# Out-projection in two phases in the last head pair of each layer, and the residual's addition on GpSimd

## The chip, the core and the metric

The kernel runs on one core of a Trainium2 chip. The metric is device time in microseconds (us) of one launch. The engines in the text: PE is TensorE (matmul), ACT is ScalarE, DVE is VectorE, Pool is GpSimd, SP issues DMAs. Each works through its own queue in order, and they wait for one another through semaphores.

## What is computed

Two layers over 1024 tokens of width 1024, in float32. Layer 0 has stick-breaking attention with 16 heads, layer 1 has differential attention with 8 heads. Each layer is:

```python
h = rms_norm(x, g_pre[i]) * (1.0 + scale) + shift
u = h @ w_in[i]
mix_in, z = u[..., :3 * BRANCH_WIDTH], u[..., 3 * BRANCH_WIDTH:]
y = attention(mix_in)                      # layer 0 or layer 1
y = (y * jax.nn.silu(z)) @ w_out[i]        # the out-projection
x = x + gate * rms_norm(y, g_post[i])      # the residual's addition
```

`shift`, `scale` and `gate` come from a projection of the conditioning vector (`ada` in the code).

## The kernel before

**Precision by splitting.** Each large matmul is done as three: an operand is split into a high part (fp32r, a copy on ACT) and a low part (the difference, a subtraction on DVE or Pool), and high x high, high x low and low x high are summed in PSUM. So a group of `GROUP` = 24 matmuls of 128x512 (`MULS` = 3 for each of `KT` = 8 blocks of 128 rows) gives one half (512 columns) of a 128-row tile.

**Stages.** After a prologue, each layer goes through 8 head pairs (in layer 0, two heads of 64; in layer 1, one head with its two maps). In a pair, all engines walk through steps: 20 in the last pair of layer 0 (16 in the others), 11 in layer 1. A step `s` scores one query tile (in layer 1 two maps, `score(p, s, 0)` and `score(p, s, 1)`), and some steps later the tile is transposed (`turn`) and weighted with the values (`values`). Between the attention's matmuls PE does a share of the next pair's in-projection (`proj.multiply`).

**The last pair of a layer** has no next pair. There PE first ends its own gate projection z, `LAST_Z`, and then does the first half of the out-projection instead (class `OutProjection`): token tiles `t` = 0 to 3 of `AHEAD` = 4, each in two halves `h`, 192 matmuls in all, cut into steps by the table `MULTIPLY`. They wait for:
- the weights' high parts (`weights_hi` on ACT, L848) and low parts (`weights_lo` on DVE, L853), in steps given by `OUT_HI_AT` and `OUT_LO_AT`. The raw weights are loaded over `h`'s low part as the z projection frees it;
- the split of y: `split_hi` on ACT (L884) and `split_lo` on DVE (L890). Rows 0 to 6 of y come from earlier pairs, row 7 from this one. So only tile 0 is split early, rows 0 to 6 (`early_split_hi`, L870, and `early_split_lo`, L876, in step `EARLY_AT`), and its first 42 matmuls (`EARLY`) come ahead of the rest; tiles 1 to 3 are split and multiplied whole, once row 7 is there;
- the two PSUM banks `bank[h]`: before the next tile's products they are copied to SBUF (`parked`) by `keep` on ACT (L935).

**After the last pair** comes a block `project_out`, behind a barrier of all engines. PE multiplies tiles 4 to 7 (`multiply(j)`, L2217), 48 matmuls each, and ACT and DVE finish the tiles `n` = 0 to 7 (a parked one and a fresh one by turns): sum of squares on ACT (L2103), statistics and scaling on DVE (L2165), then `add(dve, n)` (L2061), the residual's addition, and SP stores the tile. In layer 0, ACT and DVE normalise the result for the next layer (`renormalise`) and PE turns it (L2230, from `xn`).

In layer 0, `scan` (L1379) runs on DVE and `weigh` (L1516) on Pool. The heads' outputs are joined by `other_part` on ACT (L1290) and `add_parts` on DVE (L1402, L1405). `values_hi` and `values_lo` (L1303, L1457) split the values, and `z_gate` (L1295, L1412) does the SiLU of z. In layer 1, `add_bias` (L1881), `exponentials` (L1720), `scale_second` (L1728), `combine` (L1908) are the softmax, DVE and ACT by turns, and Pool's `norm_output` ends each group.

Of the kernel before, what the change touches and what calls it, by code (L numbers as in the profile page):

```python
# [803 lines left out]
class OutProjection:  # L804
# [3 lines left out]
    def __init__(self, nc, m, sb, layer, order, before=None):  # L808
# [6 lines left out]
        self.bank = m["pm"][6:8]  # L815

        if before:
# [38 lines left out]
    def products(self, t, h):  # L856
        return done(2 * (NT * self.layer + t) + h)

    def splits(self, t):
        return done(NT * self.layer + t)  # L860

    def rows(self, t):

        return slice(0 if t else KT - 1, KT)

    def early_split_hi(self, act, pack):

        act.wait_ge(pack.lo_done, done(4 * PAIRS - 1))
        ks = slice(0, KT - 1)
        self.nc.scalar.activation(self.y_hi[0][:, ks, :], self.m["y"][:, ks, self.tokens(0)],  # L870
                                  ACT.Copy).then_inc(self.early_hi, 1)

    def early_split_lo(self, dve):
        dve.wait_ge(self.early_hi, self.layer + 1)
        ks = slice(0, KT - 1)
        self.nc.vector.tensor_tensor(self.y_lo[0][:, ks, :], self.m["y"][:, ks, self.tokens(0)],  # L876
                                     self.y_hi[0][:, ks, :].bitcast(F32), ALU.subtract).then_inc(self.early_lo, 1)

    def split_hi(self, act, t):

        if t >= 2:
            act.wait_ge(self.product, self.products(t - 2, 1))
        ks = self.rows(t)
        self.nc.scalar.activation(self.y_hi[t % 2][:, ks, :], self.m["y"][:, ks, self.tokens(t)],  # L884
                                  ACT.Copy).then_inc(self.hi_done, 1)

    def split_lo(self, dve, t):
        dve.wait_ge(self.hi_done, self.splits(t))
        ks = self.rows(t)
# [4 lines left out]

    def multiply(self, pe, first, last, proj):

        L = KT - 1
        for n in range(first, last):
            if n < self.EARLY:
                lo = n >= 4 * L  # L900
                t, (h, i) = 0, divmod(n - 4 * L if lo else n, L if lo else 2 * L)
                k, part = (i, 1) if lo else (i // 2, (0, 2)[i % 2])
                begin, end = n in (0, 2 * L), False
                if n < 2 * L and i % 2 == 0:
# [3 lines left out]
                if begin:
                    pe.wait_ge(self.early_lo, self.layer + 1)
                    pe.wait_ge(proj.sz_done, done(2 * (PAIRS - 1) + h))  # L910
            elif n < 2 * GROUP:
                t, (h, part) = 0, divmod(n - self.EARLY, MULS)
                k, begin, end = L, False, part == MULS - 1
# [1349 lines left out]
```

## Time and profile before

| | us |
|---|---|
| median of 3 runs | 1513.88 |
| lowest, highest | 1512.8, 1515.83 |
| the profiled execution's own time | 1515.0 |
| its span in the profile | 1513.2 |

| stretch | us from the span's start |
|---|---|
| last pair of layer 0, from its step 4 | 657.3 to 757.9 |
| `project_out` of layer 0, first to last multiply | 762.1 to 811.4 |
| last pair of layer 1, from its step 2 | 1365.4 to 1456.1 |
| `project_out` of layer 1, first to last multiply | 1459.6 to 1505.9 |
| end | 1513.2 |

The profile shows one execution. Matmul ends in it are modelled and overlap, so the distance between starts is the pace, not the duration. The granted clock is a share of 2.4 GHz: 0.5 is the lower level, 1.2 GHz, and 1.00 the upper.

### The profile page before, as it was taken

The numbers are of one execution on the slowest core, as the hardware profiler recorded it, in microseconds if no ns is written. First come the engines' busy times: TensorE is split into PE (matmuls) and PEld (weight loads), VectorE is DVE, ScalarE is ACT, GpSimd is POOL, SyncE is SP. The second block draws the span as 40 slices with busy tenths as digits, with TensorE's granted clock in tenths as the row PEclk, the third lists the DMA queues.
The fourth block names the chain that finished last, engine by engine and source line by source line (L and its number), as shares of the span: only waits on it lengthen the run. The fifth ranks groups of instructions, "written<-read, shape, count | busy, mean of one in ns | idle before, by whom it ended". The sixth has DMA issues, their size and how long they took to land. (4 is left out here: it accounts for less than half of the span.)

```text
span 1513.2 us, 23339 instructions
## 1 busy us (share of the span) xinstructions
PE 1389.8 (92%) x7206; PEld 1142.9 (76%) x7206; DVE 1005.7 (66%) x1829; ACT 903.6 (60%) x1760; POOL 307.7 (20%) x248
## 2 busy tenths in 40 slices
PE   6889999999999999977986999999999999996998
PEld 3568788787878787765875788787878888884776
DVE  4557878787878787976457565656565656657426
ACT  3556666566656565762345466757676757666432
POOL 2012322232323232321000113222222222120000
PEclk8989999999999999987997999999999999997999
DMA  9111112121212121220034100011100010111014
GB/s 342 38 35 57 56 57 56 52 59 49 62 49 62 42 69 34 77 98 28 21 126 139 42 29 29 28 35 30 32 28 28 28 39 28 30 57 69 1 70 166
DMA packets 88589, 89.87 MB, mean 59 GB/s; under 512 B 3065, under 2 KB 68834, under 8 KB 88546
## 3 DMA queue, kind: packets, MB, share of 16 engines
q1 hardware_dynamic: 88256, 89.15, 18.7%
q8 instruction: 24, 0.39, 0.1%
q10 hardware_dynamic: 290, 0.18, 0.1%
q14 instruction: 19, 0.16, 0.0%
HBM read 80.92 MB, written 8.40 MB: 59 GB/s over the span
## 5 line engine op out<-in xcount | busy, mean ns | idle before, releaser
L701 PE MATMUL bank<-h_hi,w_hi 128*128 128x512 f32 x976 | 397.2, 407 | 10.6 <-DVE h_lo L610 5.5
L701 PE MATMUL bank<-h_hi,w_lo 128*128 128x512 f32 x976 | 392.6, 402 | 0.0
L701 PE MATMUL bank<-h_lo,w_hi 128*128 128x512 f32 x976 | 390.6, 400 | 0.0
L1516 POOL TENSOR_TENSOR sa<-sa,keep 128x128 f32<-128x128 f32 (+7 forms) x128 | 171.9, 1345 | 473.9 <-DVE keep L1379 473.9
L701 PEld LDWEIGHTS bank<-h_hi,w_hi 128*128 128x128 f32 x976 | 185.9, 190 | 42.7 <-issue 13.1
L701 PEld LDWEIGHTS bank<-h_hi,w_lo 128*128 128x128 f32 x976 | 185.3, 190 | 34.4
L701 PEld LDWEIGHTS bank<-h_lo,w_hi 128*128 128x128 f32 x976 | 185.5, 190 | 30.9
L1379 DVE TENSOR_TENSOR_SCAN keep<-keep 128x128 f32<-128x128 f32 (+7 forms) x128 | 175.4, 1371 | 16.2 <-ACT keep L1269 15.0
L671 POOL TENSOR_TENSOR w_lo<-w_raw,w_hi 128x1024 fp32r<-128x1024 f32 x31 | 74.0, 2387 | 338.7 <-ACT w_hi L665 338.7
L1268 ACT ACTIVATE sa<-bank 128x512 f32<-128x512 f32 (+2 forms) x192 | 94.3, 491 | 77.9 <-PE bank L1158 34.7
L1281 ACT ACTIVATE wt_hi<-bank 128x512 fp32r<-128x512 f32 (+2 forms) x192 | 87.6, 490 | 64.6 <-PE bank L1172 60.4
L1388 DVE TENSOR_TENSOR wt_lo<-bank,wt_hi 128x512 fp32r<-128x512 f32 (+2 forms) x192 | 98.4, 540 | 12.0 <-ACT wt_hi L1281 11.0
L1917 DVE TENSOR_TENSOR wt_lo<-bank,wt_hi 128x512 fp32r<-128x512 f32 (+2 forms) x96 | 50.5, 554 | 83.9 <-ACT wt_hi L1743 82.8
L1172 PE MATMUL bank<-ident,sa 128*128 128x128 f32 x576 | 88.1, 281 | 10.0 <-DVE wt_lo L1388 6.5
L1269 ACT ACTIVATE keep<-bank 128x512 f32<-128x512 f32 (+2 forms) x192 | 95.0, 495 | 0.0
L1881 DVE CUSTOM_DVE_ANT_0 b<-bank,bias 128x512 f32<-128x512 f32 (+2 forms) x96 | 51.0, 557 | 65.2 <-PE bank L1633 64.9
L1720 ACT ACTIVATE b<-b,stat 128x128 f32<-128x128 f32 (+3 forms) x64 | 49.7, 776 | 67.9 <-DVE stat L1890 38.4
L1190 PE MATMUL bank<-wt_hi,v 128*128 128x256 f32 x320 | 79.1, 280 | 8.5 <-DVE wt_lo L1388 8.5
L1632 PE MATMUL bank<-k_hi,q 128*128 128x512 f32 (+2 forms) x192 | 71.7, 374 | 13.8 <-DVE stat L1881 13.2
L1172 PEld LDWEIGHTS bank<-ident,sa 128*128 128x128 f32 x576 | 67.4, 143 | 21.7 <-issue 7.7
L1290 ACT ACTIVATE o_part<-bank 64x256 f32<-64x256 f32 x64 | 24.2, 378 | 96.1 <-PE bank L1190 96.1
L1728 ACT ACTIVATE b<-b,stat 128x128 f32<-128x128 f32 (+3 forms) x64 | 49.5, 774 | 51.5 <-DVE stat L1901 51.4
(220 smaller groups left out, 2904.2 us busy)
## 6 DMA issues: line engine op xcount, KB each, us to landing
w_raw<-in_w_in_dram SPq DMA_DIRECT2D x63, 512.0 KB, 4.0
ada_slice<-in_w_ada_dram SPq DMA_DIRECT2D x64, 256.0 KB, 2.7
p_ada<-in_w_ada_dram SPq DMA_DIRECT2D x8, 1024.0 KB, 13.2
wo_raw<-in_w_out_dram SPq DMA_DIRECT2D x8, 1024.0 KB, 4.9
p_x<-in_x_dram SPq DMA_DIRECT2D x8, 512.0 KB, 8.0
o_x<-in_x_dram SPq DMA_DIRECT2D x8, 512.0 KB, 4.0
x_between<-o_res SPq DMA_DIRECT2D x8, 512.0 KB, 2.8
o_x<-x_between SPq DMA_DIRECT2D x8, 512.0 KB, 4.0
```

Of the source, the lines that this page charges most:

```text
L671: engine.tensor_tensor(self.m["w_lo"][s][:, :, :], self.m["w_raw"][s][:, :, :], self.m["w_hi"][s][:, :, :].bitcast(F32), ALU.subtract).the ...
L701: mm = nc.tensor.matmul(self.bank[half][:, :], w[:, k, :], h[:, k, half * HALF:(half + 1) * HALF], start=(i == 0), stop=(i == GROUP - 1))
L1172: mm = nc.tensor.transpose(T[b % 2][:, j * P:(j + 1) * P], a[:, at:at + P], m["ident"][:, :])
L1190: mm = nc.tensor.matmul(O[:, c0:GW], m["v"][h][:, j, :], w[:, j, c0:GW], start=(j == 0 and w is m["wt_hi"]), stop=(j == tiles - 1 and w is ...
L1268: nc.scalar.activation(m["sa"][ring(t)][:, at:at + w], L[ch % 3][:, 0:w], ACT.Sigmoid, scale=SCALE)
L1269: nc.scalar.activation(m["keep"][KEEP[t]][:, at:at + w], L[ch % 3][:, 0:w], ACT.Sigmoid, scale=-SCALE).then_inc(gates, 1)
L1281: nc.scalar.activation(dst, T[b % 2][:, 0:w].rearrange("p (j q) -> p j q", q=P), ACT.Copy).then_inc(hi_done, 1)
L1379: nc.vector.tensor_tensor_scan(keep, keep, keep, 1.0, ALU.mult, ALU.bypass).then_inc(scanned, 1)
L1388: nc.vector.tensor_tensor(m["wt_lo"][:, js, c0:c0 + P], T[b % 2][:, 0:w].rearrange("p (j q) -> p j q", q=P), m["wt_hi"][:, js, c0:c0 + P]. ...
L1516: nc.gpsimd.tensor_tensor(a[:, at:S], a[:, at:S], m["keep"][KEEP[t]][:, at + 1:S + 1], ALU.mult).then_inc(weighted, 1)
L1632: nc.tensor.matmul(bank[:, 0:w], qs, m["k_hi"][n][:, k0:k0 + w], start=True, stop=False)
L1881: nc.vector.tensor_tensor_reduce(out=x[:, at:at + w], in0=L[ch % 3][:, 0:w], in1=m["bias"][:, at:at + w], scale=1.0, scalar=-3e38, op0=ALU ...
```

## The change

Six edits.

1. **All four tiles are begun early.** For each tile 0 to 3, rows 0 to 6 are split (now four pairs of `early_split_hi` / `early_split_lo`, in steps 4, 5, 7, 9 in layer 0 and 4, 5, 6, 7 in layer 1) and multiplied: 140 of the 192 matmuls, the first phase. Tiles 0 and 1 leave out their high x low part there (28 matmuls each), tiles 2 and 3 have it (42 each). The result goes to `parked` through ACT (`early_keep`).
2. **The second phase**, 52 matmuls, does row 7 of all four tiles, in the order 2, 3, 0, 1, and the missing high x low part of tiles 0 and 1. DVE adds it to `parked` from PSUM (`keep(dve, ...)`, eight additions of 128x512), where ACT's copy stood. In layer 1, tiles 1 and 3 use two banks of the scores there. The same number of matmuls is done as before.
3. **Weights and z.** In layer 0 the z projection ends in step 2, not 3 (16 matmuls a step, not 12), and its gating with it. The weights' high parts are made in three steps with 2, 4 and 2 blocks, not in four with 2 each, in both layers.
4. **In layer 1** the first out-projection matmuls of step 4 stand behind `turn`, and no longer ahead of `score(p, 4, 1)`.
5. **Tile 4** is split in step 18 (layer 0), not in the last step 19.
6. **The residual's addition** of tiles 0 to 6 is on Pool in both layers; the last tile's stays on DVE and also waits for Pool's.

The core of the diff:

```diff
+    HI, LO = 2 * (KT - 1), KT - 1
+    EARLY = 2 * (2 * HI + 2 * (HI + LO))
+    ALL = EARLY + 2 * (2 * MULS + 2 * (LO + MULS))
+    SECOND = (2, 3, 0, 1)
-    def early_split_hi(self, act, pack):
-        act.wait_ge(pack.lo_done, done(4 * PAIRS - 1))
+    def early_split_hi(self, act, t, pack):
+        if t == 0:
+            act.wait_ge(pack.lo_done, done(4 * PAIRS - 1))
+        elif t >= 2:
+            act.wait_ge(self.early_product, self.early(t - 2, 1))
...
+    def early_split_lo(self, dve, t, pack):
+        if t == 0:
+            dve.wait_ge(pack.hi_done, done(6 * PAIRS - 1))
+        dve.wait_ge(self.early_hi, AHEAD * self.layer + t + 1)
...
+    def late_bank(self, t):
+        return self.m["pm"][0:2] if self.layer and t % 2 else self.bank
...
+    def early_keep(self, act, t, h):
+        act.wait_ge(self.early_product, self.early(t, h if t < AHEAD - 1 else 1))
+        self.nc.scalar.activation(self.parked[t][:, h * HALF:(h + 1) * HALF], self.bank[h][:, :],
+                                  ACT.Copy).then_inc(self.early_kept, 1)
+    def keep(self, dve, t, h):
+        dve.wait_ge(self.product, self.products(t, h))
+        dve.wait_ge(self.early_kept, self.early(t, h))
+        parked = self.parked[t][:, h * HALF:(h + 1) * HALF]
+        self.nc.vector.tensor_tensor(parked, self.late_bank(t)[h][:, :], parked, ALU.add).then_inc(self.kept, 1)
...
-    LAST_Z = shares(2 * GROUP, [1] * 4 + [0] * (STEPS - 4))
-    LAST_Z_AT = [[0, 1] if s == 3 else [] for s in range(STEPS)]
+    LAST_Z = shares(2 * GROUP, [1] * 3 + [0] * (STEPS - 3))
+    LAST_Z_AT = [[0, 1] if s == 2 else [] for s in range(STEPS)]
-    OUT_HI_AT = {2 + k // 2: (k, k + 1) for k in range(0, KT, 2)}
-    EARLY_AT = 4
+    OUT_HI_AT = {2: (0, 1), 3: (2, 3, 4, 5), 4: (6, 7)}
+    EARLY_AT = {4: 0, 5: 1, 7: 2, 9: 3}
-    MULTIPLY = (shares(OutProjection.EARLY, [0] * 5 + [3, 3, 3, 3, 6]) +
...
+    MULTIPLY = shares(outp.EARLY, [0] * 5 + [2, 2, 2, 2, 3, 3, 3, 3])
+    MULTIPLY += [... shares(outp.ALL - outp.EARLY, [6, 6, 8, 8, 8, 8, 8])]
-    AHEAD_AT = [{10: (0, 1), 12: (2,), 14: (3,), STEPS - 1: (AHEAD,)}.get(s, ()) for s in range(STEPS)]
+    AHEAD_AT = [{12: (2, 3), 14: (0,), 16: (1,), 18: (AHEAD,)}.get(s, ()) for s in range(STEPS)]
...
-    MULTIPLY = (shares(OutProjection.EARLY, [0] * 4 + [5, 8, 8]) +
...
+    EARLY_AT = {4: 0, 5: 1, 6: 2, 7: 3}
+    MULTIPLY = shares(outp.EARLY, [0] * 4 + [14, 28, 28, 42, 28])
+    MULTIPLY += [... shares(outp.ALL - outp.EARLY, [24, 28])]
...
-                dve.wait_ge(scaled, 2 * (BEFORE + n) + 2)
-                add(dve, n)
+                if n == NT - 1:
+                    dve.wait_ge(scaled, 2 * (BEFORE + n) + 2)
+                    dve.wait_ge(added, BEFORE + n)
+                    add(dve, n)
...
+        @block.gpsimd
+        def _(pool):
+            for n in range(NT - 1):
+                pool.wait_ge(scaled, 2 * (BEFORE + n) + 2)
+                add(pool, n)
```

What the change moves, at three places. ACT in the last pair of layer 0, from the weights of step 2 to the values of step 4. `sa` and `keep` are the sigmoids of the step's scores, `y` the sigmoid of z, `wo_hi` two blocks of weights, `v` the values. Before:

```order
L848 ACTIVATE wo_hi<-wo_raw 128x1024 [waits o_w_loaded0] x2
L1268 ACTIVATE sa_87<-bank 128x512 [waits s_weighted,s_turned,s_logits]
...
L1290 ACTIVATE o_part<-bank 64x256 [waits s_summed,s_o_done]
...
L1295 ACTIVATE y<-bank 128x512 [waits s_group_done] x2
L848 ACTIVATE wo_hi<-wo_raw 128x1024 [waits o_w_loaded1] x2
L1268 ACTIVATE sa_84<-bank 128x512 [waits s_weighted,s_turned,s_logits]
...
L870 ACTIVATE o_ahead_hi_148<-y 128x896 [waits s_pack_lo_done,s_y_done]
L1303 ACTIVATE v_77<-bank 128x4x64 [waits s_o_done,s_turned]
```

and after:

```order
L1374 ACTIVATE y<-bank 128x512 [waits s_group_done] x2
L851 ACTIVATE wo_hi<-wo_raw 128x1024 [waits o_w_loaded0] x2
L1347 ACTIVATE sa_87<-bank 128x512 [waits s_weighted,s_turned,s_logits]
...
L1369 ACTIVATE o_part<-bank 64x256 [waits s_summed,s_o_done]
...
L851 ACTIVATE wo_hi<-wo_raw 128x1024 [waits o_w_loaded1] x2
L851 ACTIVATE wo_hi<-wo_raw 128x1024 [waits o_w_loaded2] x2
L1347 ACTIVATE sa_84<-bank 128x512 [waits s_weighted,s_turned,s_logits]
...
L898 ACTIVATE o_ahead_hi_148<-y 128x896 [waits s_pack_lo_done,s_y_done]
L1382 ACTIVATE v_77<-bank 128x4x64 [waits s_o_done,s_turned]
```

The sigmoid of z moved ahead of step 3, and four blocks of weights instead of two stand between it and the sigmoids of step 4.

PE in the last pair of layer 1, step 4, after the scores of the first map. `k_hi,q` is a score, `wt_hi,v` the values, `ident,a` a transpose. Before:

```order
L927 MATMUL bank<-wo_hi,o_ahead_hi_156 128x512 [waits d_sz_done,o_early_lo,o_w_hi_done]
L927 MATMUL bank<-wo_hi,o_ahead_lo_158 128x512
...
L1632 MATMUL bank<-k_hi_74,q_72 128x512 [waits d_biased]
...
L1654 MATMUL bank<-wt_hi,v_77 128x256 [waits d_log_done,d_lo_done]
...
L1644 MATMUL bank<-ident,a_81 128x128 [waits d_lo_done,d_weighted]
```

and after:

```order
L1713 MATMUL bank<-k_hi_74,q_72 128x512 [waits d_biased]
...
L1735 MATMUL bank<-wt_hi,v_77 128x256 [waits d_log_done,d_lo_done]
...
L1725 MATMUL bank<-ident,a_81 128x128 [waits d_lo_done,d_weighted]
...
L989 MATMUL bank<-wo_hi,o_ahead_hi_157 128x512 [waits d_sz_done,o_early_lo,o_w_hi_done]
L989 MATMUL bank<-wo_hi,o_ahead_lo_159 128x512
```

The wait for the split of y moved from ahead of the second map's scores to behind the step's attention.

DVE in the last pair of layer 1, step 5: `b_83` is a score of the second map, `a_80` what `combine` writes. Before:

```order
L1881 ISA b_83,stat<-bank,bias 128x512 [waits d_logits]
L1881 ISA stat 128x1
...
L1908 SCALAR_TENSOR_TENSOR a_80<-a_80,stat,b_82 128x640 [waits d_b_scaled]
L1917 TENSOR_TENSOR wt_lo<-bank,wt_hi 128x4x128 [waits d_hi_done]
L853 TENSOR_TENSOR wo_lo<-wo_raw,wo_hi 128x1024 [waits o_w_hi_done] x2
```

and after:

```order
L1965 ISA b_83,stat<-bank,bias 128x512 [waits d_logits]
L1965 ISA stat 128x1
...
L1992 SCALAR_TENSOR_TENSOR a_80<-a_80,stat,b_82 128x640 [waits d_b_scaled]
L906 TENSOR_TENSOR o_ahead_lo_160<-y,o_ahead_hi_158 128x896 [waits o_early_hi]
L2001 TENSOR_TENSOR wt_lo<-bank,wt_hi 128x4x128 [waits d_hi_done]
L856 TENSOR_TENSOR wo_lo<-wo_raw,wo_hi 128x1024 [waits o_w_hi_done] x2
```

The split (L906) is new: PE's next 14 products wait for it, and it stands behind the second map's scores and `combine`. Steps 6 and 7 have the same order.

## Rows read from the trace of the kernel before

**Rows 1.** Windows, layer 0: stretch, length, busy us (x) by engine, PEclk, DMA.

```profile
657.30:675.10 17.80, 11.62 (x55) 9.72 (x54) 10.64 (x16) 12.47 (x25) 3.32 (x2) 0.71 0.18 60
675.10:692.90 17.80, 13.87 (x68) 11.66 (x67) 17.14 (x19) 9.09 (x19) 4.86 (x3) 0.81 0.01 2
692.90:706.90 14.00, 8.61 (x40) 7.22 (x39) 7.57 (x10) 2.90 (x7) 0.87 (x1) 0.76 0.11 35
706.90:732.70 25.80, 22.62 (x110) 18.45 (x109) 14.28 (x23) 10.39 (x22) 3.50 (x5) 0.87 0.14 42
732.70:757.90 25.20, 25.20 (x132) 21.02 (x130) 8.72 (x21) 5.22 (x14) 1.65 (x3) 1.00 0.04 11
757.90:762.10 4.20, 0.12 (x1) 0.01 (x1) 2.10 (x3) 2.51 (x4) 0.00 (x0) 0.96 0.00 0
762.10:811.40 49.30, 48.79 (x224) 40.53 (x225) 33.69 (x67) 23.87 (x61) 0.00 (x0) 0.97 0.47 167
```

**Rows 2.** Windows, layer 1, the same columns.

```profile
1365.40:1384.30 18.90, 6.86 (x22) 4.34 (x21) 15.59 (x37) 15.95 (x25) 0.00 (x0) 0.60 0.23 88
1384.30:1414.30 30.00, 23.79 (x113) 19.52 (x111) 23.28 (x58) 19.32 (x38) 2.96 (x4) 0.90 0.00 1
1414.30:1456.10 41.80, 41.80 (x205) 35.21 (x205) 7.81 (x11) 11.15 (x20) 1.48 (x2) 0.97 0.00 1
1456.10:1459.60 3.50, 0.05 (x2) 0.07 (x1) 0.00 (x0) 1.53 (x5) 1.45 (x2) 0.78 0.00 0
```

**Rows 3.** Waits of PE, last pair of layer 0: total us, times, longest.

```profile
PE bank L927 <- DVE wo_lo L853: 5.4, 1, 5.4
PE bank L1172 <- DVE v L1459: 3.4, 1, 3.4
```

**Rows 4.** Waits of PE, last pair of layer 1.

```profile
PE bank L927 <- issue: 7.5, 1, 7.5
...
PE bank L927 <- ACT o_parked L935: 3.3, 1, 3.3
```

**Rows 5.** Timeline of PE: start, us, what, [idle before, releaser].

```profile
706.87 0.33 PE L1155 MATMUL bank<-k_hi,q 128*128 128x384 f32 x1
...
763.12 0.63 PE L2217 MATMUL bank<-wo_hi,o_ahead_lo 128*128 128x512 f32 x1
763.54 0.63 PE L2217 MATMUL bank<-wo_hi,o_ahead_hi 128*128 128x512 f32 x1
...
784.97 0.39 PE L2217 MATMUL bank<-wo_lo,o_y_hi 128*128 128x512 f32 x1
785.20 0.39 PE L2217 MATMUL bank<-wo_hi,o_y_lo 128*128 128x512 f32 x1
```

**Rows 6.** Timeline of ACT, layer 0, step 3 of the last pair.

```profile
656.79 1.28 ACT L1295 ACTIVATE y<-bank 128x512 f32<-128x512 f32 x2
657.97 2.00 ACT L848 ACTIVATE wo_hi<-wo_raw 128x1024 fp32r<-128x1024 f32 x2
```

**Rows 7.** Timeline of DVE, layer 0, steps 6 and 8, and the pair's end.

```profile
678.01 3.58 DVE L853 TENSOR_TENSOR wo_lo<-wo_raw,wo_hi 128x1024 fp32r<-128x1024 f32 x2
...
691.60 2.35 DVE L853 TENSOR_TENSOR wo_lo<-wo_raw,wo_hi 128x1024 fp32r<-128x1024 f32 x2
...
759.63 1.23 DVE L890 TENSOR_TENSOR o_ahead_lo<-y,o_ahead_hi 128x1024 fp32r<-128x1024 f32 x1 [6.25 <-ACT o_ahead_hi L884]
```

**Rows 8.** Timeline of Pool, layer 0, step 5.

```profile
677.38 2.00 POOL L1516 TENSOR_TENSOR sa<-sa,keep 128x1024 f32<-128x1024 f32 x1 [9.07 <-DVE keep L1379]
```

**Rows 9.** Timeline of DVE, layer 1, steps 3 and 6.

```profile
1380.83 1.09 DVE L876 TENSOR_TENSOR o_ahead_lo<-y,o_ahead_hi 128x896 fp32r<-128x896 f32 x1
...
1403.22 1.01 DVE L1908 SCALAR_TENSOR_TENSOR a<-a,stat,b 128x768 f32<-128x768 f32 x1
```

**Rows 10.** Groups by line: xcount, busy us, mean ns, idle before.

```profile
L1388 DVE TENSOR_TENSOR wt_lo<-bank,wt_hi 128x512 fp32r<-128x512 f32 (+2 forms) x192 | 98.4, 540 | 12.0 <-ACT wt_hi L1281 11.0
...
L2061 DVE TENSOR_TENSOR o_res<-o_res,o_x 128x1024 f32<-128x1024 f32 x16 | 19.6, 1225 | 0.5
```

More of the change, by code:

```diff
@@ L879, in split_hi @@
-    def split_hi(self, act, t):
[L881 to L885, printed above, removed]
+        self.nc.vector.tensor_tensor(self.y_lo[t % 2][:, ks, :], self.m["y"][:, ks, self.tokens(t)],
+                                     self.y_hi[t % 2][:, ks, :].bitcast(F32),
+                                     ALU.subtract).then_inc(self.early_lo, 1)
@@ L898, in multiply @@
+        ins.then_inc(self.lo_done, 1)
+    def multiply(self, pe, first, last, proj, scores_read=None):
         for n in range(first, last):
             if n < self.EARLY:
[L900 to L904, printed above, removed]
+                t, i, size = self.early_at(n)
+                h, i = divmod(i, size)
+                lo = i >= self.HI
+                k, part = (i - self.HI, 1) if lo else (i // 2, (0, 2)[i % 2])
+                if n < self.HI and part == 0:
@@ L905, in multiply @@
                     pe.wait_ge(self.weights_hi_done, KT * self.layer + k + 1)
-                if n == 4 * L:
+                if lo and t == 2 and h == 0 and k == 0:
                     pe.wait_ge(self.weights_lo_done, KT * self.layer + KT)
[L908 to L913, printed above, removed]
+                if i == 0:
+                    if h == 0:
+                        pe.wait_ge(self.early_lo, AHEAD * self.layer + t + 1)
+                    if t == 0:
+                        pe.wait_ge(proj.sz_done, done(2 * (PAIRS - 1) + h))
+                    else:
+                        pe.wait_ge(self.early_kept, self.early(t - 1, h))
@@ L932, in keep @@
[L932 to L948 removed]
+                    at = self.SECOND.index(t)
@@ new lines, in multiply @@
+                    if at == 0:
+                        pe.wait_ge(self.early_kept, self.early(AHEAD - 1, h))
+                    elif at == 1 and scores_read:
+                        pe.wait_ge(*scores_read)
+                    else:
+                        pe.wait_ge(self.kept, 2 * (AHEAD * self.layer + at - (2 if scores_read else 1)) + h + 1)
+                signal = self.product
+            if k == KT - 1:
+                y = self.last_row_lo(t) if part == 2 else self.last_row_hi(t)
+            else:
+                y = (self.y_lo if part == 2 else self.y_hi)[t % 2][:, k, :]
```

162 lines of the change are left out of this document (101 added, 61 removed).

## The prediction, made before the change was run

> **What bounds the kernel now.** I read first the busy time by stage, since only the last pair of each layer and `project_out` change. In the last pair of layer 0, PE is idle for 6.2, 3.9, 5.4 and 3.2 us in the first four windows and for nothing in the fifth; in `project_out` it is busy for 48.79 of 49.30 us [rows 1]. So the pair has two parts: up to 706.9 PE waits for others, and then it works off a heap of products that had to wait for this pair's row of y. The last pair of layer 1 is alike: 12.0 and 6.2 us idle, then 41.80 of 41.80 busy [rows 2]. Next the waits of PE: in layer 0 the longest are 5.4 us for the weights' low parts and 3.4 us for the values [rows 3]; in layer 1, 7.5 us at the first product and 3.3 us for a bank that ACT copies [rows 4]. The trace calls the 7.5 "issue"; it ends at 1382.0, just as the split of y does on DVE (1380.83 + 1.09) [rows 9], so I take it as a wait for that split. Last the clock: granted 0.71, 0.81, 0.76 and 0.87 where PE has waits, 1.00 where it has none [rows 1]. At 1.2 GHz products start 0.42 us apart, at 2.4 GHz 0.23 [rows 5]. An idle PE so costs more than its idle time.
>
> **Layer 0, up to step 10 (first phase).** The number of products stays 192, so nothing is won but order. Before, 42 of them are done when step 10 is scored, at 706.87 [rows 5]; now 4 x 14 + 21 = 77. The 35 more are 35 x 0.23 = 8.0 us of work taken off the heap.
> When is step 10 reached? Against it: ACT meets the sigmoid of z (1.28) and four blocks of weights (4.0, not 2.0) ahead of the values [rows 6], so the values come some 3.3 us later and PE waits for them. DVE gets a second and a third split of 1.1 us [rows 9] (the nearest row, the same shape in layer 1) in steps 5 and 7; PE meets them at its first products of steps 7 and 9 and waits about 0.8 and 1.8 us, and 0.8 for the transposes' low parts in step 7. For it: the weights' low parts are wanted in step 9's second half and no longer in step 8; DVE has them at about 702, so the 5.4 us go. And 14 products stand in a row where 6 or 7 did, so PE is less often idle. Following each queue through steps 3 to 9 I get 15.5 us of idle time down to about 10, and about 5 of the 8 us that the lower clock costs there (busy time times what is missing of the clock: 11.62 x 0.29 + 13.87 x 0.19 + 8.61 x 0.24) saved. That is 10.5 us less loss and 8.0 more work: step 10 at about 704.4. If the clock gives nothing back, it is 709.
>
> **Layer 0, from step 10 (second phase).** Before, 51.0 us: 150 products at 0.23 are 34.2, idle 3.2, low clock 25.8 x 0.13 = 3.4, which leaves 10.2 for attention [rows 1]. Now 115 products, 26.2, and the 10.2: 36.4. To this come waits that are new. (a) ACT's copy of tile 3's first half is queued in step 11 but waits for its second half, which ends step 12; behind it on ACT stand the sigmoids of step 12 and a transpose's copy: about 2 us for PE in step 13. (b) The second phase has only 6 to 8 products a step, and tile 3's and tile 0's wait until DVE has added tile 2's and 3's bank. That addition is new on DVE; the nearest row is a subtraction from PSUM, 0.54 us in the mean, so 0.5 to 0.7 each, eight in all. It stands behind the scan, the low parts and the `ada` sum of its step: about 3.5 and 1.8 us. Sum of waits 7.5 (4 if the `ada` slices come early, 12 if ACT and DVE get out of step). PE ends at 704.4 + 36.4 + 7.5 = 748.3, and 1 us more for the clock, so 8.6 before 757.9. Then the barrier: the 4.2 us hold ACT's copy and split of tile 4 and DVE's split (1.23) [rows 1, 7]. The split is now in step 18, so I take 2.8. Layer 0's pair: -8.6 - 1.4 = **-10.0**, between -14 and -4.
>
> **The addition on Pool.** It takes 1.225 us on DVE [rows 10]; the nearest operation on Pool, the same shape, takes 2.00 [rows 8]: 0.8 later for each tile. In both `project_out` PE is the bound, and the last tile's addition stays where it was; ACT waits for stores, but has to wait for PE's product after that anyway. DVE gets 7 x 1.2 us free in each layer. What can be won is only PE's idle 0.5 us [rows 1]. A thing speaks against it: while Pool ran from 677.38 to 679.38 [rows 8], two weight blocks on DVE took 3.58 us, and 2.35 without it [rows 7]. So an addition on Pool may cost DVE up to 1.2 us on a split beside it, which eats what it frees. I take -0.5, between -1 and +1.5.
> The Trainium skill (GPSIMD Engine Reference, 8. Key points) says that GpSimd shares its SBUF interfaces with VectorE and contends with instructions that have two SBUF inputs, and (4.1 Engine selection) that elementwise work on a tile belongs on VectorE. The trace agrees with the first. By the second the kernel would lose 0.8 us for each addition on the path, 5.6 a layer; I find none there.
>
> **Layer 1.** Edit 4 takes away the 7.5 us wait, but what stands ahead of it is late too. The second map's scores of step 4 need a bank that DVE's step 4 frees; DVE gets there 1.0 us later (two more weight blocks on ACT, 2.0, less the split, 1.09), so PE goes on at about 1384.1, a wait of 9.6. Then PE waits 1.1 for the split of tile 0. In steps 5, 6 and 7 the next tile's products stand behind a split that DVE does only after that step's last scores: bias and maximum 0.9, `combine` 1.0, split 1.1 [rows 9], 3.0 us; PE has between 0.5 and 2 us of values and transposes to fill them. That leaves 2.5, 0.9 and 1.9. In step 9, 1.3 for the late splits behind ACT's two copies and 1.8 for DVE's first addition, behind the last transpose's low part. Sum 19.1 in place of 14.9 (7.5, 3.3 and 2.4, and two small ones), +4.2; runs of 14 products get some clock back, -1.7; and the end of the pair loses ACT's two copies ahead of the last norm, -0.4 of 3.5 [rows 2]. **+2.1**, between -5 and +11: the lower end if PE's own work covers most of the splits, the upper is the clock, below.
>
> **Sum.** -10.0 - 0.5 + 2.1 = -8.4. The profiled execution took 1515.0, so 1506.6; it lies 1.1 above the median of 1513.88, so the median after is **1505.5**.
>
> **The rivals.**
> A, the forecast: layer 0 gains 6 to 13, layer 1 loses up to 5 or gains 2. 1500 to 1510.5. 57%.
> B, both layers gain. For it: PE is idle 18.2 us in layer 1's pair and more work is ready. Against it: the order of DVE there, which I can follow row by row. Layer 0 -12, layer 1 -5: 1496. 13%.
> C, the change doesn't do what it says: the products come early, but the pair is then bound by the attention's chain through ACT, DVE and Pool, which have as much to do as before. For it: DVE is busy 17.14 of 17.80 us in the second window [rows 1] and gets four splits and eight additions. Layer 0 -4, layer 1 +3: 1512.5, within 3 us of the time before. 16%.
> D, slower: the clock. Each of the five waits in layer 1 from step 5 on is followed by some 14 products. Where the clock falls at each, they cost 14 x 0.19 = 2.7 us more, 13 in all, 2.3 of which I have counted: +11. With layer 0 at -7 this is +5.6, 1519.5. It decides from three such waits on. For it: 0.71 to 0.87 in windows with waits of 1 to 5 us [rows 1]. Against it: 0.90 in layer 1's second window, with 6.2 us idle [rows 2]. 14%.
> The Trainium skill (TensorE: Matmul & The Clock Gate, "A second HAM failure mode") says that short idle times between groups of matmuls are enough to make the clock go up and down. By it D is what happens.
>
> **How the numbers follow.** A difference of 0.2%, 3 us, is about what a measurement of this kernel can tell from none. Faster by more: A and B, 70%. Within: C, 16%. Slower: D, 14%. The range leaves out D but for its edge, and the far half of B: 1498 to 1515.5.
>
> **What would show it.** In the profile after: step 10 of layer 0 (its score with 128x384) at 703 to 706; PE idle for 6 to 9 us between there and the pair's end, in front of second-phase products, with DVE's addition as releaser; no wait for the weights' low parts over 1 us; the pair's PE work done at about 749; some 2.8 us of barrier. In layer 1, waits for the split of y in steps 4 to 7 that sum to 6 us, and a longer first wait than 7.5. `project_out` at 49 and 46 us as before. Wrong it would be if layer 1's pair ended much earlier than 90.7 us after 1365.4, if the values of step 4 in layer 0 were not late, or if `project_out` changed by over 1.5 us.

## The result, and the profile after

The changed kernel takes 1509.88 us (median of 7 runs, 1508.15 to 1512.66), the kernel before 1515.07 in the same sessions: a ratio of 0.9969, 95% interval 0.9959 to 0.9978, so 4.7 us faster (the two medians lie 5.2 apart). The forecast was 8.4. The profiled execution has a span of 1507.5 us in place of 1513.2. The direction was as forecast and the time lies in the range. The size was not: Pool and layer 1 cost more than forecast, and layer 0's pair gave a little more.

Busy time by stage of layer 0, the seven windows that answer to those of [rows 1] (cut at the same scores of the pair):

```profile
655.20:672.80 17.60, 11.59 (x61) 9.65 (x62) 11.54 (x16) 14.86 (x27) 3.32 (x2) 0.81 0.01 1
672.80:690.30 17.50, 15.91 (x89) 13.16 (x88) 17.47 (x19) 9.57 (x21) 4.87 (x3) 1.00 0.02 5
690.30:699.60 9.30, 8.12 (x47) 6.75 (x46) 9.17 (x12) 3.60 (x7) 1.08 (x2) 1.00 0.15 50
699.60:723.00 23.40, 22.01 (x118) 18.15 (x117) 11.43 (x19) 8.36 (x22) 3.26 (x4) 1.00 0.13 37
723.00:747.00 24.00, 19.05 (x88) 15.51 (x86) 15.00 (x34) 6.97 (x16) 1.69 (x3) 0.86 0.07 20
747.00:748.50 1.50, 0.10 (x1) 0.00 (x0) 1.14 (x3) 0.00 (x0) 0.00 (x0) 1.00 0.00 0
748.50:799.30 50.80, 47.63 (x224) 39.47 (x225) 35.97 (x60) 24.10 (x61) 18.50 (x7) 1.00 0.44 156
```

PE is idle for 6.0, 1.6 and 1.2 us in the first three windows, where it was 6.2, 3.9 and 5.4, and the clock is at full in the second and third, where it was 0.81 and 0.76. In the fifth, 5.0 us idle and 0.86 are new, where PE was never idle before. The sixth window, the barrier, is 1.5 us in place of 4.2. The last, `project_out`, is 1.5 us longer than the 49.3 of before, at a clock of 1.00 in place of 0.97: PE is now idle there for 3.2 us, not for 0.5. And DVE, which has seven additions less, is busy for 35.97 us there, not for 33.69.

The same for layer 1, against [rows 2]:

```profile
1353.70:1372.60 18.90, 5.69 (x20) 3.15 (x19) 14.62 (x37) 17.04 (x26) 0.00 (x0) 0.66 0.23 89
1372.60:1402.40 29.80, 25.19 (x105) 20.55 (x105) 17.95 (x41) 13.78 (x28) 1.47 (x2) 0.81 0.00 1
1402.40:1451.80 49.40, 44.06 (x213) 36.26 (x213) 18.78 (x39) 17.44 (x33) 2.96 (x4) 0.97 0.00 1
1451.80:1454.70 2.90, 0.03 (x1) 0.00 (x0) 0.32 (x1) 0.89 (x2) 1.45 (x2) 1.00 0.00 0
```

The four windows make 101.0 us in place of 94.2; 26.0 us idle in place of 21.7; and the second window is at a clock of 0.81 where it was at 0.90.

PE's waits after the change (total us, times, longest), first layer 0's pair from step 10 on, which answers to [rows 3], then layer 1's pair, to [rows 4]:

```profile
PE bank L989 <- DVE o_parked L1005: 4.6, 2, 2.8
PE bank L2312 <- PEq L1175: 1.4, 1, 1.4
PE bank L989 <- DVE o_ahead_lo L939: 1.0, 1, 1.0
```

```profile
PE bank L1713 <- DVE stat L1965: 11.8, 4, 7.8
PE bank L989 <- DVE o_ahead_lo L906: 5.7, 3, 2.7
PE bank L2312 <- PEq L1687: 2.9, 1, 2.9
PE bank L989 <- DVE o_parked L1005: 2.3, 1, 2.3
```

The stages of every kernel of this study, in us, from the profiled executions. "Ahead" is what comes before the last pair of layer 0, up to the first score of its step 0, and has the same code in all. "From 0" is layer 0's pair from that score to the first product behind it. "Pair 0" and "pair 1" are counted from the transposes of their v. In layer 1 these lie 6.8 us ahead of step 2, where the windows above begin, so its pair took 101.0 before and 107.8 after, the 94.2 and 101.0 from above. In layer 0 they lie in step 4, so "pair 0" leaves out steps 0 to 3, in which edit 3 works. "Out" is layer 0's `project_out` with the second norms, up to layer 1's first product.

```
kernel                        ahead  from 0  pair 0   out   middle  pair 1   end
before                        635.0   127.1   102.6   66.6   529.8   101.0   53.6
after                         632.6   115.9    89.8   68.1   530.2   107.8   52.8
e1  two phases, layer 0       633.1   114.1    88.0   65.7   530.1   100.9   53.6
e2  two phases, layer 1       634.2   127.2   102.7   66.6   530.3   104.8   52.8
e3  after, additions on DVE   634.0   114.1    88.0   66.4   530.7   107.7   52.7
e4  before, additions on Pool 635.3   127.2   102.7   70.0   530.1   102.5   52.7
e5  before, unused Pool work  635.5   127.3   102.8   74.4   529.5   102.5   52.6
e6  e3, started later         635.0   117.2    91.1   68.9   529.8   107.2   52.7
e7  e1, DVE's adds ahead      634.8   111.4    85.3   65.7   529.8   102.5   52.7
e8  before, layer 0's times   634.3   127.3   101.2   66.6   529.6   101.1   53.7
e9  e3, weights spread        636.1   113.6    87.5   65.2   530.3   106.8   52.8
e10 e3, splits ahead          635.6   117.2    91.1   65.2   529.7   103.7   52.8
e11 e1, tile 4 in last step   636.0   113.2    87.1   65.2   529.9   101.8   52.6
e12 e7, adds further ahead    634.1   113.1    87.0   66.8   530.0   101.0   51.1
e13 e2, started later         633.5   127.3   102.8   68.9   530.1   107.2   52.7
e14 e7 + e9 + e10             636.1   112.3    86.2   66.0   530.6   103.2   52.8
```

Stages with the same order differ by up to 3.6 us (layer 0's pair in e9 and e10), and the code ahead by 3.5. One profile is one draw, so the verdicts below go by the timed runs, and the profiles say where. Of the 5.7 us between the spans before and after, 2.4 come from the code ahead, which nothing changed. And by "pair 0" the new order looks 1.6 us better than it is: e8 seems to win 1.4, and from its step 0 it wins nothing, as its time says too.

### The profile page after: what moved, and what is told of

Read it like the earlier page. It is cut to its first block and busy times, and to the rows that moved or that the text cites. A ratio compares the mean times of both kernels' runs of the same rounds, so it can differ in the third digit from the quotient of the medians.

```text
span 1507.5 us, 23392 instructions
## 1 busy us (share of the span) xinstructions
PE 1382.1 (92%) x7206; PEld 1136.6 (75%) x7206; DVE 1014.1 (67%) x1837; ACT 907.1 (60%) x1766; POOL 344.9 (23%) x262
## 5 line engine op out<-in xcount | busy, mean ns | idle before, releaser
L701 PEld LDWEIGHTS bank<-h_lo,w_hi 128*128 128x128 f32 x976 | 185.1, 190 | 30.8
```

Source lines behind the costliest of these rows:

```text
L701: mm = nc.tensor.matmul(self.bank[half][:, :], w[:, k, :], h[:, k, half * HALF:(half + 1) * HALF], start=(i == 0), stop=(i == GROUP - 1))
```

## The experiments

### Which part gives and which takes: e1 to e4

e1 and e2 put the old class, tables and loops of the out-projection back for one layer, with the addition on DVE:

```diff
-    outp.append(OutProjection(nc, m, sb, 1, tuple(range(NT)), outp[0]))
+    outp.append(OldOutProjection(nc, m, sb, 1, tuple(range(NT)), outp[0]))   # e1; in e2 that of layer 0
```

> The two-phase projection in layer 0 alone, with the new times of its splits and weights; layer 1 and both project_out as before. Theory: the whole gain is here and the change loses it again in layer 1's last pair and in project_out. Layer 0's pair, from the first score with 128x128 slices near 651 us to the first product of project_out, is 12 to 14 us shorter than before, project_out takes 49.3 us again, layer 1's pair 94.2: in all 13 us below the kernel before, a ratio of 0.9915 (0.990 to 0.993). Rival: layer 1's pair is longer in the changed kernel because of where it starts, whatever order it has; then it takes about 101 us here too and the ratio is 0.996.

1502.77 us against 1515.59, ratio 0.9916 (0.9903 to 0.9929), 12.8 us. The theory had 13, and layer 1's pair is back at 100.9, so the rival is out.

> The two-phase projection in layer 1 alone; layer 0 and both project_out as before. Theory: layer 1's last pair takes 101 us in place of 94.2, so the kernel is 6 to 7 us slower than before, ratio 1.0043. By the prediction's own term it is 2.1 us slower, ratio 1.0014. Rival (the loss belongs to the combination with layer 0 or with the addition on Pool): no difference, 1.000.

Ratio 1.0019 (1.001 to 1.0028): 2.9 us slower. That is near the prediction's 2.1 and not the 6 to 7 of the theory that I had formed from the profile after. The pair takes 104.8 and not 107.8. What makes 3 us of difference in the same order is asked again in e6 and e13.

e3 is the change without its edit 6, e4 is that edit alone. The core of e3:

```diff
-                    dve.wait_ge(added, BEFORE + n)
-                    add(dve, n)
+                add(dve, n)
...
-        @block.gpsimd
-        def _(pool):
-            for n in range(NT - 1):
-                pool.wait_ge(scaled, 2 * (BEFORE + n) + 2)
-                add(pool, n)
```

> The change with the residual's addition back on DVE in both layers. Theory: in layer 0's project_out PE waits 2.4 and 0.8 us for the normalised tiles because Pool takes 2.64 us for an addition where DVE takes 1.2; without Pool it takes 49.3 us again in place of 50.9. Layer 1's project_out has no second norm and stays within 0.5 us. So 1.0 to 1.6 us less than the changed kernel, ratio to before 0.996. Rival: the 1.6 us come from the order of tile 4's split or from what project_out finds at its start; then it stays at 50.9 us, ratio 0.997.

Ratio 0.9946 (0.9933 to 0.996), where the change has 0.9969: the addition on Pool costs 3.5 us by these, and the two intervals just touch. In the profiles "out" falls by 1.7 us, from 68.1 to 66.4, and layer 1's end stays (52.8, 52.7).

> The kernel before with the addition of tiles 0 to 6 on Pool, nothing else. Theory: +1.6 us in layer 0's project_out and -0.8 in layer 1's end, so +0.8, ratio 1.0005. By the prediction's term -0.5 us, ratio 0.9997. Rival (Pool pays in both layers, and what is lost in layer 0 is due to the other edits): -1 to -2 us, ratio 0.999.

Ratio 1.0012 (1.0003 to 1.002): 1.8 us slower. The prediction had -0.5, with +1.5 as its worst. Step by step from e1 over e3 to the change: -12.8 for layer 0, +4.5 for layer 1 beside it (0.9946 less 0.9916), +3.5 for Pool. These add up to the -4.7 of the change because each is a difference to the step before. The parts measured alone, -12.8, +2.9 and +1.8, make -8.1: 3.4 us are missing, about as much as the intervals together leave open. So the size of each part is known only to 2 or 3 us; its sign is clear of the noise.

### Why Pool costs: e5

Two pieces of DVE's timeline in `project_out` of the changed kernel, and Pool's beside them (start, us):

```profile
765.40 3.30 POOL L2147 TENSOR_TENSOR o_res<-o_res,o_x 128x1024 f32<-128x1024 f32 x1 [5.10 <-DVE o_res L2251]
770.87 2.34 POOL L2147 TENSOR_TENSOR o_res<-o_res,o_x 128x1024 f32<-128x1024 f32 x1 [2.17 <-DVE o_res L2251]
```

```profile
765.23 1.22 DVE L2237 TENSOR_TENSOR o_ahead_lo<-y,o_ahead_hi 128x1024 fp32r<-128x1024 f32 x1
766.37 2.35 DVE L2242 TENSOR_TENSOR stat<-stat 128x1 f32<-128x1 f32 x1
...
771.12 0.16 DVE L2265 RECIPROCAL stat<-stat 128x1 f32<-128x1 f32 x1 [0.27 <-ACT stat L2203]
771.32 2.43 DVE L2267 TENSOR_SCALAR o_xn<-o_res,stat 128x1024 f32<-128x1024 f32 x1
```

An operation on one column takes 2.35 us and ends at 768.72, where Pool's ends (768.70). Pool's own took 3.30 and not 2.34, since it started while DVE's split still had 1.0 us to go. So they do not share, they take turns: what starts first runs, and the other stands still. The reciprocal beside Pool's third addition stays at 0.16. By form, in the whole of `project_out` with the second norms, first the changed kernel and then e3 (xcount | busy us, mean ns):

```profile
L2267 DVE TENSOR_SCALAR o_xn<-o_res,stat 128x1024 f32<-128x1024 f32 x8 | 11.1, 1382 | 0.3
L2251 DVE SCALAR_TENSOR_TENSOR o_res<-o_parked,stat,o_gate 128x512 f32<-128x512 f32 x8 | 7.2, 941 | 0.1
L2242 DVE TENSOR_TENSOR stat<-stat 128x1 f32<-128x1 f32 x8 | 5.7, 706 | 5.4 <-DMA o_gate<-gate_rows 4.7 <-ACT o_res L2189 0.5
```

```profile
L2264 DVE TENSOR_SCALAR o_xn<-o_res,stat 128x1024 f32<-128x1024 f32 x8 | 6.0, 754 | 0.3
L2251 DVE SCALAR_TENSOR_TENSOR o_res<-o_parked,stat,o_gate 128x512 f32<-128x512 f32 x8 | 5.7, 748 | 0.1
L2242 DVE TENSOR_TENSOR stat<-stat 128x1 f32<-128x1 f32 x8 | 1.3, 157 | 7.3 <-DMA o_gate<-gate_rows 6.5 <-ACT o_res L2189 0.6
```

These three forms cost DVE 24.0 us in place of 13.0, 11.0 more, against 7 x 1.225 = 8.6 that it gave away. That the turns and not Pool's slower addition are what is late had to be shown, so e5 leaves the additions on DVE and lets Pool work for nobody:

```diff
+            if layer == 0:
+                for r in (1, 2):
+                    nc.gpsimd.memset(m["sa"][r][:, :], 0.0).then_inc(scratch_set, 1)
+            for n in range(NT - 1 if layer == 0 else 0):
+                pool.wait_ge(scratch_set, n + 2)
+                pool.wait_ge(scaled, 2 * (BEFORE + n) + 2)
+                nc.gpsimd.tensor_tensor(m["sa"][0][:, :], m["sa"][1][:, :], m["sa"][2][:, :],
+                                        ALU.add).then_inc(scratch_set, 1)
```

> The kernel before, with every addition on DVE as it was; in layer 0's project_out Pool adds two scratch tiles of 128x1024 into a third, seven times, each from the moment when it would have got the residual's addition. Nobody waits for these. It tells apart why the addition on Pool costs 1.7 us and more there. Theory (Pool and DVE keep each other from SBUF): DVE's operations that fall beside a Pool operation take up to 2.4 us in place of 0.15 to 1.2, and layer 0's project_out with the second norms takes 1.5 to 4 us more than the 66.6 of before; ratio 1.001 to 1.003. Rival (the addition's own 2.4 us on Pool in place of 1.2 are what is late): 66.6 us again, ratio 1.000.

Ratio 1.0049 (1.0033 to 1.0064), 7.4 us, with "out" at 74.4: the theory's direction, at about twice the size that it allowed (1.5 to 4 us). PE's waits for normalised tiles, before, in the changed kernel and in e5:

```profile
PE bank L2230 <- DVE o_xn L2178: 8.2, 3, 5.5
PE bank L2325 <- DVE o_xn L2267: 10.2, 4, 4.8
PE bank L2466 <- DVE o_xn L2403: 11.7, 5, 4.9
```

These waits explain 3.5 of the 7.8 us that "out" grew. For the other 4.3 PE is busy for longer with the same products, 58.33 us for 54.02, at a granted clock of 0.84 for 0.88. Rows of DVE, then of Pool:

```profile
778.80 1.23 DVE L2285 TENSOR_TENSOR o_res<-o_res,o_x 128x1024 f32<-128x1024 f32 x1
779.94 3.42 DVE L2376 TENSOR_TENSOR o_ahead_lo<-y,o_ahead_hi 128x1024 fp32r<-128x1024 f32 x1
...
787.10 0.16 DVE L2401 RECIPROCAL stat<-stat 128x1 f32<-128x1 f32 x1 [0.27 <-ACT stat L2342]
787.30 2.23 DVE L2403 TENSOR_SCALAR o_xn<-o_res,stat 128x1024 f32<-128x1024 f32 x1
```

```profile
778.91 3.37 POOL L2441 TENSOR_TENSOR sa<-sa,sa 128x1024 f32<-128x1024 f32 x1 [2.91 <-DVE o_res L2390]
785.65 3.32 POOL L2441 TENSOR_TENSOR sa<-sa,sa 128x1024 f32<-128x1024 f32 x1 [3.37 <-DVE o_res L2390]
```

A result that nobody reads costs more than the real addition, since DVE keeps its 1.2 us and pays the turn too. So the turns suffice as the cause, and the rival, that only Pool's longer addition is late, is out. How much that adds in the change was not measured apart.

The Trainium skill (SBUF — State Buffer, "SBUF: two separate sides") calls the port pair of the two "an exclusive lock, not a bandwidth split", taken by a DVE operation in a fast two-port mode, or with two SBUF inputs, or by one of GpSimd, for the whole instruction. The trace agrees: 2.35 us for one column (two SBUF inputs), 2.43 for the norm, 0.16 for the reciprocal.

### Layer 0: e8, e11, e7, e12

> The kernel before with only the new times in layer 0: the z projection in steps 0 to 2, the weights' high parts of steps 3 and 4 a step earlier. The projection stays in one phase. Theory (the gain of e1 is the 35 products more that are done before step 10, and that PE with them runs at the full clock): -1 to +1 us, ratio 0.9993 to 1.0007, the wait of 5.4 us for the weights' low parts stays. Rival (the gain comes from the weights' parts being there earlier): -4 us or more, ratio below 0.9975.

Ratio 1.0000 (0.999 to 1.0009). The wait for the weights' low parts stays at 5.4 us. Edit 3 gives nothing alone, so the gain of e1 needs the two phases, with the shorter barrier that comes with them.

```diff
-    AHEAD_AT = [{12: (2, 3), 14: (0,), 16: (1,), 18: (AHEAD,)}.get(s, ()) for s in range(STEPS)]
+    AHEAD_AT = [{12: (2, 3), 14: (0,), 16: (1,), 19: (AHEAD,)}.get(s, ()) for s in range(STEPS)]
```

> The kernel of e1 (two phases in layer 0 alone) with tile 4's split in the last step again in place of step 18. Theory: between PE's last product of the pair and the first of project_out lie 4.1 to 4.5 us, as before the change, in place of 1.5, and the whole is 2.6 us more than e1, ratio 0.9933. By the prediction's term (1.4 us for this edit) it is 0.9925. Rival (project_out waits for its gate rows and norms anyway): as e1, 0.9916.

Ratio 0.9902 (0.9885 to 0.9919), not slower than e1 at all, and 1.7 us between the end of the pair's last product and the next stage, as in e1. Both the theory and the prediction's term are out. What held the barrier before is in ACT's timeline of the kernel before:

```profile
758.06 0.60 ACT L935 ACTIVATE o_parked<-bank 128x512 f32<-128x512 f32 x1 [5.32 <-PE bank L927]
758.55 1.05 ACT L884 ACTIVATE o_ahead_hi<-y 128x1024 fp32r<-128x1024 f32 x1
```

Tile 4's copy stood on ACT behind a copy of the bank that waited for PE's last product. The new order does that parking on DVE, and the copy costs nothing in step 18 or in step 19.

e7 takes DVE's additions out from behind the ada sum, e12 also from behind the weights' low parts:

```diff
                     for q, t in tiles(p, s, first):
                         weights_lo(q, t)
+                    for t, h in () if project else KEPT[s]:
+                        outp.keep(dve, t, h)
                     for half in (Z_AT if project else LAST_Z_AT)[s]:
...
-                    for t, h in () if project else KEPT[s]:
-                        outp.keep(dve, t, h)
```

> The kernel of e1 (two phases in layer 0 alone), with DVE's eight additions of the bank moved ahead of the ada slice's sum in their steps, behind the low parts of the weights. In the changed kernel PE waits 2.8 and 1.8 us for two of these additions. Theory (they stand behind other DVE work): the waits fall to about 1.8 and 1.0 us, 1.5 to 2 us less than e1, ratio to before 0.9905. Rival (what waits is the bank's own chain, or ACT's copies): no difference to e1, 0.9916.

Ratio 0.9902 (0.9887 to 0.9918), 1.4 permille under e1, with intervals that overlap widely; e11, where the additions stand as in e1, has the same ratio. So the timed runs do not show this gain, but the waits show the theory. PE's two waits for the additions, first in the changed kernel and then in e7:

```profile
726.28 0.47 PE L989 MATMUL bank<-wo_hi,o_ahead_lo 128*128 128x512 f32 x1 [2.84 <-DVE o_parked L1005]
...
730.41 0.93 PE L989 MATMUL bank<-wo_lo,o_ahead_hi 128*128 128x512 f32 x3 [1.75 <-DVE o_parked L1005]
```

```profile
727.47 0.47 PE L989 MATMUL bank<-wo_hi,o_ahead_lo 128*128 128x512 f32 x1 [1.83 <-DVE o_parked L1005]
730.94 0.93 PE L989 MATMUL bank<-wo_lo,o_ahead_hi 128*128 128x512 f32 x3 [1.09 <-DVE o_parked L1005]
```

> The kernel of e7 with DVE's additions another place ahead, in front of the low parts of the attention's weights too. Theory (what is left of the two waits, 1.8 and 1.1 us, is the low parts' 0.6 and the scan's 0.4 to 0.7): another 0.5 to 1 us less in these two, but the values wait for the low parts, so -0.5 to +0.5 in the whole, ratio to before 0.990. Rival (the additions are what PE waits for and nothing else there matters): -1 us or more, ratio 0.9893.

Ratio 0.9903 (0.9887 to 0.992): no more was won there. e7, e11 and e12 are the fastest kernels of the study, some 15 us under the kernel before and some 10 under the change.

### Layer 1: e6, e13, e9, e10, e14

e6 and e13 move the start of layer 1 by extra products in front of layer 0's `project_out`, and change nothing in layer 1:

```diff
+            if layer == 0:
+                pe.wait_ge(lo_done, outp.splits(AHEAD))
+                for i in range(16):     # e13: 10
+                    nc.tensor.matmul(bank[0][:, :], y_hi[0][:, 0, :], m["wo_hi"][:, 0, 0:HALF], start=True, stop=True)
```

> The two-phase projection in both layers with the addition on DVE (the kernel of e3), and 16 extra products, whose result is overwritten, at the start of layer 0's project_out: 4 to 7 us more there, nothing changed in layer 1. Theory (the same order in layer 1 costs 104.8 or 107.8 us by where its waits fall against the clock's level): layer 1's pair, 107.7 us in e3, comes out different, 104.5 to 106.5, with fewer low stretches, though its idle time stays at 26.1. Rival (the length belongs to what precedes, the new layer 0): 107.7 again. The whole is 0 to 6 us over e3.

Layer 1's pair takes 107.2 us, so this shift did not bring the shorter pair back: the expectation missed, and it could not tell the two apart. The ratio is 0.9981 (0.9971 to 0.9991), 5.3 us over e3.

> The kernel of e2 (two phases in layer 1 alone) with 10 extra products, whose result is overwritten, at the start of layer 0's project_out: 2 to 4 us more there, and nothing else changed. In e2 layer 1's pair took 104.8 us with 26.1 idle and 5.1 us of busy time lost to the low clock; in the change 107.8, 26.1 and 8.2. Theory (where low stretches fall depends on when the pair starts): the length changes, to between 105.5 and 108, the idle time stays 26.1. Rival (the new layer 0 lengthens layer 1's pair in the change, the old one does not): 104.8 again.

107.2 with 26.1 us idle, in the kernel that had taken 104.8 with the old layer 0; ratio 1.0056 (1.0036 to 1.0076, from two runs) with some 2.3 us of the extra products in it. So the pair can come out long without the new layer 0. Two stretches of 4 us at the same places of the order, 42 and 90 us after the transposes of v, first in e2 and then in e13:

```profile
1400.27:1404.27 4.00, 3.37 (x15) 2.79 (x16) 3.73 (x6) 0.82 (x2) 0.00 (x0) 1.00 0.00 0
...
1448.27:1452.27 4.00, 4.00 (x19) 3.29 (x19) 1.81 (x4) 0.00 (x0) 0.00 (x0) 1.00 0.02 4
```

```profile
1401.68:1405.68 4.00, 4.00 (x12) 3.10 (x12) 2.88 (x5) 0.00 (x0) 0.00 (x0) 0.57 0.00 0
...
1449.68:1453.68 4.00, 3.97 (x11) 3.18 (x12) 1.67 (x3) 0.00 (x0) 0.00 (x0) 0.57 0.02 4
```

The same order, the same idle time, another start: 19 products in 4 us at the granted 1.00, or 11 at 0.57, near the lower of the two levels. Both stretches come behind a wait of PE, of 2.66 and 2.26 us in both kernels, and whether the clock falls there is not settled by the order. That the later start is what decides is not shown: each length is that of one execution, and two executions of one kernel may differ as much (the timed runs of e2 spread over 4.2 us). Of the five kernels that have this order unmended, e2 alone came out short. Windows of 1 us each (busy time times what is missing of the clock) give 5.1 us lost in e2, 7.5 in e13, 8.2 in the change and 6.5 before.

e9 spreads ACT's weight blocks, e10 puts DVE's splits ahead of its combination:

```diff
-    OUT_HI_AT = {1: (0, 1), 2: (2, 3, 4, 5), 3: (6, 7)}
+    OUT_HI_AT = {1: (0, 1), 2: (2, 3, 4), 3: (5, 6), 4: (7,)}
```

> The kernel of e3 (two phases in both layers, additions on DVE), with ACT's high parts of the weights in layer 1 spread as 2, 3, 2 and 1 blocks over steps 1 to 4 in place of 2, 4 and 2 over steps 1 to 3. In e3 PE waits 7.8 us before the second map's scores of step 4, with four blocks (3.9 us) on ACT ahead of an exponential for which DVE waits 3.4 us. Theory (the prediction's: two more blocks on ACT, 2.0 us, are what is late there): the first wait is 0.9 to 1.9 us shorter, layer 1's pair has 1 to 2 us less idle time than the 26.1 of e3. Rival (the chain through the split of y decides, not the weights): 26.1 again. In the whole it is -1 to -2 us to e3 if the clock's stretches stay where they are, ratio 0.9935; they may hide it.

```diff
+                    if s in EARLY_AT and not project:
+                        outp.early_split_lo(dve, EARLY_AT[s], pack)
                     if 1 <= s <= NT:
                         combine(p, s - 1)
-                    if s in EARLY_AT and not project:
-                        outp.early_split_lo(dve, EARLY_AT[s], pack)
```

> The kernel of e3 with DVE's splits of y in layer 1's steps 4 to 7 ahead of the combination of the two maps in place of behind it. In e3 PE waits for these splits 0.7, 2.7 and 1.3 us. Theory (they stand behind DVE's work of the step, as the prediction had it): each such wait falls by 0.6 to 0.9 us, idle 26.1 becomes 24 to 24.5, and the whole is 1 to 3 us less than e3, ratio 0.993. Rival (the combination feeds the transposes, and what PE gains at the splits it loses there): no difference, 0.9946.

PE's first long wait in the changed kernel, and in e9, one block less on ACT:

```profile
1372.12 0.47 PE L1713 MATMUL bank<-k_hi,q 128*128 128x128 f32 x1 [7.82 <-DVE stat L1965]
```

```profile
1369.57 0.47 PE L1713 MATMUL bank<-k_hi,q 128*128 128x128 f32 x1 [6.87 <-DVE stat L1965]
```

0.95 us for a block of 1.0, and 25.1 us idle in place of 26.1. Ratio 0.9941 (0.9924 to 0.9957), which the timed runs can't tell from e3's 0.9946. e10: the waits for the splits fall from 0.65, 2.66 and 1.34 to none, 1.86 and 0.41, 23.8 us idle, and the ratio is 0.9924 (0.9907 to 0.994), as expected; the intervals still touch. The fourth wait for a split, of 1.7 us, stays, and in e10 the trace puts it down to ACT's copy of the bank. Both causes that the prediction had named, the weight blocks and DVE's order, are shown by the waits; the gain in time is not clear of the noise in either run.

> Two phases in both layers, additions on DVE, with the edits of e7 (DVE's additions ahead of the ada sum in layer 0), e9 (weights spread) and e10 (splits ahead of the combination) together. Theory (the waits add up): layer 1's pair has 26.1 - 1.0 - 2.3 = 22.8 us idle and takes 102.7 to 103.5 us, and the whole is 1501 to 1502 where before has 1515, ratio 0.9915, so two phases in layer 1 still do not pay against e7's 0.9902. Rival (with these waits gone layer 1 pays): ratio 0.989 or less.

22.9 us idle, 103.2 us, ratio 0.9913 (0.9896 to 0.9929). The waits add up as expected, and with them taken away two phases in layer 1 are still no better than one phase, 0.9902 in e7.

## Why the prediction missed

**Pool, -0.5 against +1.8 (e4) to +3.5 (e3 against the change).** This is the step that failed. I had the row that shows the contention, a DVE operation of 3.58 us in place of 2.35 beside Pool's [rows 7, 8], and read it as a price of at most 1.2 us on one split, and as one that freed time pays. It was the end of a turn: Pool's operation had 1.4 us left when DVE's began, and DVE lost 1.2. DVE stands for as long as Pool's operation has left, up to 2.4 us, whatever its own size. The second error was "in both `project_out` PE is the bound". PE's transposes stand in its queue ahead of the next tile's products and wait for DVE's norm, so there DVE's delay is PE's.

**Layer 1, +2.1 against +2.9 alone and +4.5 beside the new layer 0.** The idle time was near, +4.3 against the +3.8 forecast, and so was each wait: 9.6, 1.1, 2.5, 0.9, 1.9, 1.3 and 1.8 forecast; 7.8, 0.7, 2.7, 1.3, 1.7, 1.3 and 2.3 measured. The first came out short in part because the wait one step ahead of it grew by 0.6 us. The term that failed is the clock: I let runs of 14 products give back 1.7 us, and the profile has 1.7 us more lost (8.2, not 6.5). With 0.8 us more of work this makes the profile's +6.8.

Rival D had the clock fall at each of the five waits from step 5 on and put +11 on top of the +2.1; its total of +5.6 has both, while my range for layer 1 ended at +11 alone. In the changed kernel the clock is at its lower level behind two of the five, those of 2.7 and 2.3 us. A third low stretch, of 20.5 us, lies over the long first wait; before the change there were also three within the pair, the longest of 17.1 us. In e2, with the same order, only the one over the first wait is left, and 5.1 us are lost in place of 8.2. So some 3 us of the layer's loss are not set by the order. The rule of the Trainium skill that stood beside D (TensorE: Matmul & The Clock Gate, "A second HAM failure mode") describes two of these five waits in the one execution and none in the other.

**Layer 0's pair, -10.0 against -11.2 (profile, from step 0) and -12.8 (e1, with nothing else in it).** Inside the range, by errors of both signs. Step 10 was scored at 699.58 and not at 704.4:

```profile
699.58 0.33 PE L1230 MATMUL bank<-k_hi,q 128*128 128x384 f32 x1
```

Of these 4.8 us, 2.4 are a start of the pair that was earlier in this execution, in code that nothing changed. The rest is mine. The values of step 4 were 1.8 us late, counted from the pair's first score, and not 3.3. PE's wait for them, before and after:

```profile
664.01 0.45 PE L1172 MATMUL bank<-ident,sa 128*128 128x128 f32 x1 [3.45 <-DVE v L1459]
663.43 0.45 PE L1247 MATMUL bank<-ident,sa 128*128 128x128 f32 x1 [3.62 <-DVE v L1539]
```

The first score stands at 634.98 and 632.62, so the wait ends 29.0 and 30.8 us behind it; in e8, with edit 3 alone, 30.8 too. I left the sigmoid of z (1.28) in the queue of step 3, but edit 3 had moved it with the projection into step 2, where ACT had stood idle:

```profile
649.36 1.28 ACT L1374 ACTIVATE y<-bank 128x512 f32<-128x512 f32 x2 [0.50 <-PE bank L701]
```

From step 4 to step 10 PE was idle for 8.8 us where I had 10, and the clock took 2.2 where I had 3.

From step 10 to PE's end it took 47.5 us, not 44.9, with 6.3 us of waits for 7.5 forecast: 4.6 behind the additions (5.3), 1.4 behind ACT's copy of tile 3 and the splits after it (2), 0.4 for the gates. 2.7 us went to the clock where I had 1, and the work itself was 2 us more, which I can't place. The barrier shrank by 2.7 and not by 1.4, and for another reason than the one I gave (e11).

**The sum.** Between the span's -5.7 and the forecast of -8.4 lie 2.7 us. Stage by stage, each against its forecast: -2.4 ahead of the pair, which is no effect of the change, -1.2 in layer 0's pair, +2.0 for Pool's place in layer 0, +0.4 in the middle, +4.7 in layer 1's pair and -0.8 at the end. So the first term is luck, and the +4.7 holds some 3 us that another execution of the same order may not have. Of what I had named as signs of being wrong, the values of step 4 were late by only half, and layer 0's `project_out` changed by 1.5 us, the very limit.

## What to carry to other kernels

Before moving work to Pool, list what DVE does at the same time: each operation of the forms that were held here may stand for the whole of Pool's, so the move pays only where DVE has nothing to do or nobody waits for DVE. Two phases pay where PE is starved early and overloaded later, as in layer 0; in layer 1, where PE's early idle time is a chain through ACT and DVE, more ready products did not fill it, since they need splits from the same two engines. And when a copy holds a barrier, ask what it stands behind in its queue before moving it.

## What the runs showed that I had not expected

Pool and DVE take turns on SBUF operands: a DVE addition on 128x1 takes 2.35 us beside Pool and 0.16 without it, and a reciprocal takes 0.16 in both. Unused work on Pool cost 7.4 us. The same order of layer 1's pair, with the same 26.1 us idle, took 104.8 us in one execution and 107.2 in another, which started 1.4 us later in the program, with one stretch at the lower clock in the first and three in the second. What decides between them stays open.
